# Attention scores: the low rotary product of two key blocks as two 64-row products on different halves of the array

## The edit

The last product of each block leaves the loop over the blocks. For the first block it becomes a product of 64 rows, `qr2[0:64]` by `krl[0:64]`; for the second a product of 64 rows on the upper partitions, `q_up` by `krl[64:128]`, issued directly behind it. For this, the low part of the key for tiles 4 to 7 is written to rows 64 to 127 of `krl`, and ACT writes a second copy of the query's high part of the eight prompt tiles to partitions 64 to 127 of `q_room`. The room shares its addresses with `gt`, so that gates for branch B are loaded after the last scores, and the first two heads' copies wait for the evacuations of the tiles that used `gt`. The zeros of `krl` and the waits for them are gone. A sample step has its one product of 64 rows.

```diff
+        with ExitStack() as s:
+            q_room = sb(s, "q_room", [P, 2, TP], F32R)
         gt = sb(ctx, "gt", [P, 2, T])
+        q_up = [q_room[ROPE:P, n] for n in range(2)]
@@ SP, ahead of the steps
-            sp.wait_ge(S["evac"], 3 * G_B)
-            for j in range(2):
-                sp.dma_start(gt[:, j, :], g_d[KD + j]).then_inc(gt_in[j], 16)
@@ SP, in the loop over the steps, ahead of load_o
+                if n == STEPS + 1:
+                    sp.wait_ge(S["scores_pe"], STEPS)
+                    for j in range(2):
+                        sp.dma_start(gt[:, j, :], g_d[KD + j]).then_inc(gt_in[j], 16)
@@ PE, scores(n)
-                    if h < 2:
-                        pe.wait_ge(S["consts_dve"], 2 * GRP + h + 1)
@@
                     pe.matmul(out, hd["qr2"][:, q], hd["kr2"][:, k], start=False, stop=False)
-                    last = pe.matmul(out, hd["qr2"][:, q], hd["krl"][:, k], start=False, stop=True)
+                for o in range(0, kn, BANK):
+                    w = min(BANK, kn - o)
+                    out, k = bank(s_bank(n) + o // BANK, w), slice(k0 + o, k0 + o + w)
+                    if o == 0:
+                        last = pe.matmul(out, hd["qr2"][0:ROPE, q], hd["krl"][0:ROPE, k], start=False, stop=True)
+                    else:
+                        last = pe.matmul(out, q_up[h % 2][:, q], hd["krl"][ROPE:P, k], start=False, stop=True)
@@ ACT, high_head(x), a rotary piece
+                    if c0 < NCH_P:
+                        if x < 2 * PIECES:
+                            act.wait_ge(S["evac"], 3 * (G_A + 7 + h))
+                        act.activation(q_up[h % 2][:, t], o[0:ROPE], ACT.Copy)
                     act.activation(hd["qr2"][0:ROPE, t], o[0:ROPE], ACT.Copy).then_inc(S["x_rot"], 1)
@@ DVE, low_head(x), a rotary piece
-                    dve.tensor_tensor(hd["krl"][0:ROPE, t], o[ROPE:P], f32(hd["kr2"][ROPE:P, t]),
+                    rows_ = slice(ROPE, P) if c0 == HC else slice(0, ROPE)
+                    dve.tensor_tensor(hd["krl"][rows_, t], o[ROPE:P], f32(hd["kr2"][ROPE:P, t]),
                                       ALU.subtract).then_inc(S["x_lo"], 1)
@@ DVE
-                        dve.wait_ge(S["x_hi"], 1)
-                        dve.memset(f32(heads[0]["krl"][ROPE:P]), 0.0).then_inc(S["consts_dve"], 1)
-            dve.memset(f32(heads[1]["krl"][ROPE:P]), 0.0).then_inc(S["consts_dve"], 1)
```

More of the change, by code:

```diff
@@ L2475, in _ @@
                     x = head_piece(i, s)
-                    if x == 0:
-                        dve.wait_ge(S["x_hi"], 1)
-                        dve.memset(f32(heads[0]["krl"][ROPE:P]), 0.0).then_inc(S["consts_dve"], 1)
                     if x is not None:
```

## The computation

```
k = concat([k_nope, k_r])                  # 128 + 64 channels per head, 8 heads
q = rmsnorm(q) * g;  k = rmsnorm(k) * g
q = concat([q[:128], rope(q[128:])]);  k = concat([k[:128], rope(k[128:])])
s = einsum('bqhd,bkhd->bhqk', q, k) * 192**-0.5
p = softmax(s);  out = p @ v
```

## Where the time went without the edit

| | |
|---|---|
| median of 3 runs | 2108.03 us (2107.7 to 2110.09) |
| the profiled execution | 2108.47 us |
| its span | 2106.8 us, mean granted clock 0.988 |
| PE, weight loads | 2046.3 us busy (97%), 1685.5 us |
| DVE, ACT, POOL | 1361.8, 945.0, 911.2 us busy |
| the attention steps | 732 to 1072 us |

### Its profile

The page is one execution under the profiler, slowest core; times in us unless marked ns, Lnnn a source line. Parts: engine busy times, 40 slices in busy tenths (PEclk is TensorE's granted clock), DMA queues, the critical chain, the costliest instruction groups (busy, mean ns, idle before and its releaser), DMA issues.

```text
span 2106.8 us, 33204 instructions
## 1 busy us (share of the span) xinstructions
PE 2046.3 (97%) x13240; PEld 1685.5 (80%) x13240; DVE 1361.8 (65%) x1631; ACT 945.0 (45%) x1183; POOL 911.2 (43%) x642
## 2 busy tenths in 40 slices
PE   7999999999989999999999999799999999999997
PEld 7888888878778888888888877677777777777775
DVE  7864455456766477777755348967666767766774
ACT  7212211102545366666641032455556555655563
POOL 2975555566556276666643500322222322222221
PEclk9999999999999999999999999899999999999999
DMA  4223444323657622222133532588888778888873
GB/s 150 103 103 131 162 165 148 119 79 115 227 206 247 226 96 86 66 91 91 41 125 131 175 126 101 212 327 315 314 310 303 278 266 307 313 313 314 302 286 105
DMA packets 168937, 398.98 MB, mean 189 GB/s; under 512 B 16512, under 2 KB 88192, under 8 KB 168832
## 3 DMA queue, kind: packets, MB, share of 16 engines
q1 hardware_dynamic: 154096, 344.43, 44.6%
q0 software_dynamic: 7680, 20.98, 4.4%
q10 hardware_dynamic: 7056, 32.12, 4.2%
HBM read 318.19 MB, written 79.30 MB: 189 GB/s over the span
## 4 chain that ended last, share of the span: by engine, by line
PE 83%; DVE 11%; ACT 3%; POOL 1%; issue 1%; DMA 0%; SPq 0%; DVEq 0%; POOLq 0%; ACTq 0%
PE PS L1605 25%; PE PS L421 13%; PE PS L422 13%; PE PS L423 13%; PE PS L1636 8%; PE PS L1399 2%; DVE small L2490 2%; DVE topi L2617 1%; DVE topv L2615 1%; DVE work L2619 1%; ACT prob L2011 1%; PE PS L1386 1%; PE PS L1329 1%; PE PS L1390 1%; PE PS L1387 1%
## 5 line engine op out<-in xcount | busy, mean ns | idle before, releaser
L421 PE MATMUL PS<-act_hi,w_hi 128*128 128x256 f32 (+1 forms) x800 | 275.5, 344 | 12.0 <-DVE stg L2391 7.1
L422 PE MATMUL PS<-act_lo,w_hi 128*128 128x256 f32 (+1 forms) x800 | 271.4, 339 | 0.0
L423 PE MATMUL PS<-act_hi,w_lo 128*128 128x256 f32 (+1 forms) x800 | 271.0, 339 | 0.0
L985 POOL TENSOR_SCALAR prob<-prob,small 128x1024 f32<-128x1024 f32 (+1 forms) x80 | 200.4, 2506 | 121.0 <-DVE small L2505 121.0
L1055 POOL DMA_INDIRECT y_s<-ob_s,ixs_s x16 | 43.8, 2740 | 351.4 <-DVE ob_s L2777 351.4
L421 PEld LDWEIGHTS PS<-act_hi,w_hi 128*128 128x128 f32 x800 | 153.1, 191 | 29.0 <-issue 8.5
L1605 PE MATMUL PS<-ehi,xT_hi 128*128 128x512 f32 x520 | 165.4, 399 | 0.6 <-DVE xT_lo L2691 0.4
L423 PEld LDWEIGHTS PS<-act_hi,w_lo 128*128 128x128 f32 x800 | 152.7, 191 | 16.6
L422 PEld LDWEIGHTS PS<-act_lo,w_hi 128*128 128x128 f32 x800 | 153.1, 191 | 14.2
L1605 PE MATMUL PS<-elo,xT_hi 128*128 128x512 f32 x520 | 160.6, 390 | 0.0
L1605 PE MATMUL PS<-ehi,xT_lo 128*128 128x512 f32 x520 | 160.5, 390 | 0.0
(11 more groups left out here) (374 smaller groups left out, 5476.3 us busy)
## 6 DMA issues: line engine op xcount, KB each, us to landing
raw<-in_w_gate SPq DMA_DIRECT2D x64, 1024.0 KB, 8.8
raw_more<-in_w_up SPq DMA_DIRECT2D x32, 1024.0 KB, 11.9
raw_w<-in_w_up SPq DMA_DIRECT2D x32, 1024.0 KB, 16.5
w_raw<-in_w_in SPq DMA_DIRECT2D x16, 1024.0 KB, 6.3
w_raw<-in_w_down SPq DMA_DIRECT2D x15, 1024.0 KB, 5.7
stg<-in_w_down SPq DMA_DIRECT2D x15, 1024.0 KB, 7.8
gt<-in_w_down SPq DMA_DIRECT2D x15, 1024.0 KB, 13.1
raw_end<-in_w_down SPq DMA_DIRECT2D x15, 1024.0 KB, 15.1
```

The lines of the kernel that those rows point to most:

```text
L421: pe.matmul(out, lh, rh, start=first, stop=False)
L422: pe.matmul(out, lh, rl, start=False, stop=False)
L423: return pe.matmul(out, ll, rh, start=False, stop=last)
L985: pool.tensor_scalar(prob[:, n % 3, 0:kn], prob[:, n % 3, 0:kn], prec[:, s:s + 1], None, ALU.mult).then_inc(S["norm_pool"], 1)
```

## Measured

The edit cost 0.63% of the run time.

The changed kernel takes 2121.43 us (median of 6 runs, 2119.36 to 2124.35) against 2108.09 (6 runs): ratio 1.0063, 95% interval 1.005 to 1.0075. It is 13.3 us slower; 13.9 were forecast. Its profiled execution took 2119.36 us, with a span of 2117.6.

A forecast was written before the change was run, and what follows sets the result against it. PE's own stream in the attention steps was taken as the bound: 13.3 (shape switches) + 4.0 (copies) - 3.4 (waits given back) = +13.9 us on 2108.5, less 0.4 between profiled and median runs, gives 2122 us, range 2112 to 2131.

The forecast's parts named there:

- What bounds the kernel: In the 80 attention steps PE's own stream sets the time, busy 334.9 of 340.0 us; added time counts, less small waits.
- PE per prompt step: End of a prompt step's scores: 0.81 us with the shape switches against 0.69 before, +0.12 each, 64 times +7.7 us.
- That halves overlap: In prompt steps the two 64-row products run side by side on PE; without overlap, 0.23 us more per step.
- PE per sample step: Sample steps pair nothing: 0.59 us against 0.24 before, +0.35 each, 16 times +5.6 us, before waits given back.
- The ACT and DVE chain: Seventh to eleventh step of seven heads: two copies delay ACT and DVE 1.17 us, 0.57 beyond PE's extra; +4.0 us.
- rival 1: In the attention steps the extra copies find room on ACT and DVE: +7.2 us, 2115 us; chance 0.15.
- PE's extra beside the chain: Over a head's five prompt steps PE's extra 0.60 us, less 0.39 of existing waits, would alone add 0.21.
- Waits given back in steps 4, 74 and 75: Attention steps where PE waits over 0.4 us each: these waits absorb 1.3 us of the 3.4 given back.
- The loads of gt: Moved behind the last scores, issued near 1075 us, 30 us before DVE's use at 1109.31; costed at nothing.
- Rival 2: In prompt steps the 64-row halves run in turn, +0.35 us on each of 64: +21.9, 2130 us; chance 0.10.
- rival 3: Switching between whole array and row halves is free: 2094 us, or 2110 if ACT's chain binds; chance 0.14 in all.
- rival 4: The 64-row products run as ordinary passes without switch or overlap, only copies cost: +8.4, 2116 us; chance 0.03.

The follow-up runs named there:

- two trips: Changed kernel with each 64-row product issued behind its own block's products, so a prompt step enters and leaves the 64-row shape twice; 2151.32 us, ratio 1.0202.

## Afterwards

### Why the prediction was right, and where its steps missed

The direction, the size and the cause came out: +13.3 us against +13.9, by switches and copies. But the terms were further off than the sum. In the stretch the forecast meant +13.9 and +15.3 was measured; that the total comes nearer, with 13.3, is owed to the scatter ahead of the attention and is luck.

- *What bounds the kernel.* Right: the 0.12 us per prompt step on PE's way showed in the stretch, except where a wait took them in.
- *PE per prompt step*, +0.12 from entry 0.32 and exit 0.44, priced from column strips and one entry into 64 rows. Measured 0.32 and 0.43, and +0.12 in the second and third steps of a head.
- *That halves overlap*, taken over from strips: right, 0.21 per prompt step.
- *PE per sample step*, +0.35 less waits of 0.16 to 0.17, so +0.19. Measured +0.15 and +0.14: the exit takes 0.31 and not 0.33, and in rows 6 the transposition, which started late, had part of its weights uncovered already. Over 14 such steps some 0.6 us too much.
- *The ACT and DVE chain.* The mechanism and the sign against rival 1 were right. The place was right for ACT and DVE, and only in part for PE: the prediction let it wait for pt_lo at the transposition of the eleventh step, and it waits 1.0 us for krl at the turn of the ninth. Mis-sized was the term of a copy: 0.60, the distance of L1971 behind L1970, where it costs 0.74. The copy to the upper rows starts as its predecessor ends (853.16 + 0.38, then 853.56), while behind the same kind of predecessor L1970 of the kernel before starts 0.11 ahead of its end (timeline of ACT, kernel before):

```profile
852.20 0.37 ACT L2018 ACTIVATE ostg<-PS 128x256 f32<-128x256 f32 x1
852.46 0.58 ACT L1970 ACTIVATE qr<-PS 64x512 fp32r<-64x512 f32 x1
```

  From the seventh step to the transposition of the eleventh the way grew by 1.46 and not by 1.17 per head: 2.0 us too little. Why the copy is not overlapped was not tested; it differs from L1970 only in the tile and the partitions that it writes.
- *PE's extra beside the chain.* I let PE alone lose 0.21 per head there. Without the copies it lost nothing: the five steps' extra vanished in waits of 0.59, of which I had read 0.39. So by my steps PE alone was to cost 7.2 us (rival 1's sum) and the copies 6.7; the runs gave 4.9 and 10.4. Two misses of opposite sign, 2.3 too much and 3.7 too little, stand behind a sum that fits, and that they nearly cancel is luck.
- *Waits given back in steps 4, 74 and 75* (counted from 0): nearly right. The fifth step of the first head grew by 0.07, steps 74 and 75 by -0.01 and 0.01, but the prompt step before 74 kept its 0.12. And one of the two waits for GpSimd lies in step 2, not in those three (timeline of PE, kernel before):

```profile
741.86 1.09 PE L1399 MATMUL PS<-ident,prob 128*128 128x128 f32 x8 [0.67 <-POOL prob L985]
```

  Steps 1 to 3 did not grow at all, which the forecast did not have: 0.4 us.
- *The loads of gt* cost nothing, as forecast, but they do not go out two microseconds behind the last scores. SP's queue in the kernel after:

```profile
1079.46 8.48 SPq L739 DMA_DIRECT2D o_d<-ostg  x2
1087.98 0.93 SPq L767 DMA_DIRECT2D gt<-g_d  x2
1089.02 0.36 SPq L749 DMA_DIRECT2D stg<-o_d  x1
```

  and DVE's first use of them:

```profile
1120.38 3.38 DVE L2544 TENSOR_TENSOR gt<-PS,gt 128x512 f32<-128x512 f32 x6 [8.12 <-PE PS L426]
```

  The store ahead of them waits for the values of an earlier pair, so they go out 6.4 us behind the start of the last scores (1081.6). DVE is still idle for PE ahead of their use, 8.12 us where it was 8.18, and PE waits for neither. Removed memsets and `consts_dve`: nothing to see.

Rival 2 fell with the overlap, rival 3 with two trips, rival 4 with the 0.32 and 0.43 of the timeline. Rival 1 was wrong about the copies where they stand and nearly right where they stand late (1.9 us instead of 10.4).

### What to carry to other kernels

A half-array product saves a pass only where enough of them are done per change of shape: here a pair gains 0.23 us and its entry and exit cost 0.35. Before adding a copy to an engine that is half idle, look who stands behind the place where it goes in; the same copy cost 10.4 us ahead of a hand-over and, taken from SBUF, 1.9 behind it. And a price read from starts must be summed over neighbours, since one short distance may pay for the long one behind it.

### What was not expected of the hardware

A copy of 64 rows from the lower PSUM partitions to the upper ones started 0.02 us behind the end of its predecessor, in all 14 such places of the steps; behind the same two kinds of predecessor, the same copy to the lower partitions started 0.10 to 0.11 ahead of it in the kernel before. The lower copy that follows an upper one does not start early either (854.16, 0.01 behind). Why is not shown. And an entry to 64 rows added 0.09 us both behind a product of 512 columns (0.32 for 0.23) and behind a transposition (0.20 for 0.11), while weights were not loaded ahead across a change of shape in either direction.
